# A wait ahead of Pool's weight sums for the second seven-product step of each SwiGLU half-step

**Profiler page.** One profiled execution on the slowest core, in us unless ns is written; L12 is line 12 of the kernel. 1 busy time (PEld: TensorE's weight loads), 2 busy tenths in 40 slices (PEclk: granted clock), 3 DMA queues, 4 the chain that ended last, 5 costly groups with the idle time before them and its releaser, 6 DMA issues.

```text
span 1125.1 us, 20194 instructions
## 1 busy us (share of the span) xinstructions
PE 1088.9 (97%) x8512; PEld 943.1 (84%) x8512; DVE 775.9 (69%) x937; ACT 449.7 (40%) x632; POOL 448.0 (40%) x289
## 2 busy tenths in 40 slices
PE   6899999999999999899999999999999999999997
PEld 5799899988998888777787667888898899989986
DVE  5998479936986566543456377656997489927964
ACT  6543245413444434311223566434443144414432
POOL 0662169505823000313301289523481279307812
PEclk9999999999999999899999999999999999999998
DMA  6234233332323322113102001032233233332322
GB/s 227 75 123 150 75 111 91 134 94 96 103 85 99 107 75 76 38 58 133 39 27 63 27 2 36 22 95 77 74 112 112 82 106 112 115 110 76 103 84 75
DMA packets 34590, 98.45 MB, mean 88 GB/s; under 512 B 3664, under 2 KB 10320, under 8 KB 32848
## 3 DMA queue, kind: packets, MB, share of 16 engines
q1 hardware_dynamic: 34224, 97.26, 26.5%
q10 hardware_dynamic: 288, 0.08, 0.0%
HBM read 95.24 MB, written 2.10 MB: 87 GB/s over the span
## 4 chain that ended last, share of the span: by engine, by line
PE 86%; DVE 8%; ACT 3%; issue 2%; DMA 0%; POOL 0%; DVEq 0%; ACTq 0%
PE bank L593 24%; PE bank L594 24%; PE bank L595 24%; PE bank L2114 3%; PE bank L1900 2%; PE bank L1867 1%; PE bank L1888 1%; DVE hb_lo L717 1%; DVE w_lo L1021 1%; DVE cv L1612 1%; PE bank L2172 1%; DVE w_lo L1098 1%; PE bank L2169 1%; PE bank L1707 1%; DVE x L960 1%
## 5 line engine op out<-in xcount | busy, mean ns | idle before, releaser
L593 PE MATMUL bank<-hb_hi,w_hi 128*128 128x256 f32 x1064 | 295.9, 278 | 6.9 <-DVE w_lo L1021 3.4
L595 PE MATMUL bank<-hb_hi,w_lo 128*128 128x256 f32 x1064 | 295.0, 277 | 0.0
L594 PE MATMUL bank<-hb_lo,w_hi 128*128 128x256 f32 x1064 | 295.0, 277 | 0.0
L593 PEld LDWEIGHTS bank<-hb_hi,w_hi 128*128 128x128 f32 x1064 | 200.7, 189 | 8.9 <-DVE w_lo L1098 4.1
L595 PEld LDWEIGHTS bank<-hb_hi,w_lo 128*128 128x128 f32 x1064 | 200.7, 189 | 0.0
L594 PEld LDWEIGHTS bank<-hb_lo,w_hi 128*128 128x128 f32 x1064 | 200.6, 188 | 0.2
L593 PE MATMUL bank<-act_hi,w_hi 128*128 128x512 f32 (+1 forms) x460 | 180.3, 392 | 10.2 <-DVE w_lo L1034 9.8
L594 PE MATMUL bank<-act_lo,w_hi 128*128 128x512 f32 (+1 forms) x460 | 179.7, 391 | 0.0
L595 PE MATMUL bank<-act_hi,w_lo 128*128 128x512 f32 (+1 forms) x460 | 179.5, 390 | 0.0
L1015 ACT ACTIVATE w_hi<-raw 128x1536 fp32r<-128x1536 f32 (+1 forms) x67 | 108.8, 1623 | 161.6 <-PE bank L595 161.6
L1021 DVE TENSOR_TENSOR w_lo<-raw,w_hi 128x1536 fp32r<-128x1536 f32 (+1 forms) x67 | 159.2, 2376 | 15.9 <-ACT w_hi L1015 15.3
(11 more groups left out here) (312 smaller groups left out, 1718.2 us busy)
## 6 DMA issues: line engine op xcount, KB each, us to landing
raw<-in_gate_up SPq DMA_DIRECT2D x43, 1024.0 KB, 5.4
raw<-in_w_in SPq DMA_DIRECT2D x13, 1024.0 KB, 4.9
raw<-in_down SPq DMA_DIRECT2D x8, 1024.0 KB, 5.2
raw<-in_down SPq DMA_DIRECT2D x16, 512.0 KB, 4.3
raw<-in_down SPq DMA_DIRECT2D x8, 768.0 KB, 4.2
raw<-in_w SPq DMA_DIRECT2D x8, 512.0 KB, 4.0
x<-in_x SPq DMA_DIRECT2D x4, 512.0 KB, 7.5
raw<-in_w_out SPq DMA_DIRECT2D x4, 512.0 KB, 4.6
```

The source lines that it names most:

```text
L593: pe.matmul(out_ap, wh, xh, start=first, stop=False)
L594: pe.matmul(out_ap, wh, xl, start=False, stop=False)
L595: return pe.matmul(out_ap, wl, xh, start=False, stop=last)
```

**Old kernel.**

| what | before |
|---|---|
| time, median of 3 runs | 1126.64 us (1125.02 to 1127.02) |
| profiled execution, its own time | 1126.86 us |
| span of the profiled execution | 1125.1 us |
| PE matmul busy | 1088.9 us (97%) |
| DVE busy | 775.9 us (69%) |
| ACT busy | 449.7 us (40%) |
| Pool busy | 448.0 us (40%) |
| chain that ended last | PE 86%, DVE 8%, ACT 3%, issue 2% |

**Task.**

```python
def rmsnorm(x, w):
    xf = x.astype(jnp.float32)
    y = xf * lax.rsqrt(jnp.mean(xf * xf, axis=-1, keepdims=True) + EPS)
    return (y * w.astype(jnp.float32)).astype(x.dtype)

def swiglu(x, w_gate, w_up, w_down):
    return (jax.nn.silu(x @ w_gate) * (x @ w_up)) @ w_down

# in reference(), D_FF = 2816:
h = rmsnorm(x, ffn1_norm[l])
x = x + 0.5 * swiglu(h, ffn1_w_gate[l], ffn1_w_up[l], ffn1_w_down[l])
...
h = rmsnorm(x, ffn2_norm[l])
x = x + 0.5 * swiglu(h, ffn2_w_gate[l], ffn2_w_up[l], ffn2_w_down[l])
```

**Patch.** Pool does the sums of the first seven-product step as before. Ahead of the five operations of the second one it now waits on the semaphore that DVE raises after each low token block, until the third one of this half-step (hb 1, 0, 3) is made. There are seven such blocks in a half-step, f is 0 or 1, and FFN[f][PLAIN] is the first seven-product step.

```diff
         def pool_ffn(pool, f):
             pool_first_sums(pool, FFN[f][PLAIN])
+            pool.wait_ge(hb_lo_dve, 7 * f + 3)
             pool_first_sums(pool, FFN[f][PLAIN + 1])
             pool.wait_ge(post_done, 5 * FFN[f][PLAIN].n + 1)
             for st in FFN[f][PLAIN + 2:]:
```

**Outcome.** The kernel now needs 0.6% more time.

| what | before | after |
|---|---|---|
| time, median of 7 runs | 1126.01 us (1123.18 to 1127.02) | 1131.81 us (1128.21 to 1136.06) |
| ratio to before, 95% interval | | 1.006 (1.0038 to 1.0081) |
| profiled execution, its own time | 1126.86 us | 1128.21 us |
| its span | 1125.1 us | 1126.4 us |
| DVE busy | 775.9 us | 779.3 us |

The kernel became slower by 5.8 us (1131.81 - 1126.01).

What follows compares the result with a forecast made beforehand. DVE was taken to set the pace where the change acts. The terms summed as 1126.6 + 1.7 (first half-step) + 3.4 (second half-step) = 1131.7 us, range 1127.9 to 1133.6.

Steps and rivals of the forecast that it cites:

- The price of a turn: DVE and Pool both working from SBUF: they take turns, each Pool operation costing DVE 1.1 us.
- The first half-step: Low weight sums and last four low blocks: five turns 5.7 us, less 1.1 and 2.9, last block 1.7 us later.
- PE's wait of 2.62 us for the low weight sums: First half-step: it nearly closes, yet PE starts the third seven-product step 1.7 us later.
- The second half-step: From the low blocks at 807.81 us to PE's start at 815.42: three turns more, 3.4 us later.
- After both places PE shows no wait for long, so nothing gives this back: After the two slowed stretches: the 1.7 and 3.4 us lost stay lost.
- The other side: DVE keeps the port, Pool slips behind low blocks, PE's waits close: 1123.3 us; faster by over 0.2% had chance 0.1.
- the rival: Second seven-product step: sums and ACT's high parts come 8 us later; held-back 32-column run keeps 1130 to 1133 us; no chance given.

**Why the prediction was right.**

**The main cause.** The wait moves five Pool operations, the weight sums of a later step, to where DVE makes the low weight sums and the low token blocks that PE multiplies next, and each of the five holds DVE up by about 1.1 us. The four last low blocks of a half-step took 4.62 us before and 8.96 after. With the same wait and Pool's five operations cut from 512 columns to 32, which leaves out most of these sums, the four blocks took 4.86 us, and the kernel 1119.60 us instead of 1131.81. The wait as such costs nothing that shows.

**The price of a turn: right.** 1.1 us was put for what one Pool operation costs DVE. It was (8.96 - 4.62) / 4 = 1.09 us on the low blocks, and 3.46 - 2.35 = 1.11 on the low weight sums. In these stretches DVE and Pool take turns one by one: of DVE's run of six operations the first, already under way, took 1.22 us, and the other five, one for each Pool operation, 2.30 to 2.32. It is not a strict rule. Earlier in the same execution a Pool operation of 512 columns took 3.11 us (at 36.44 us), while DVE ended one token sum and did the next as well, at 1.22 us each; why it passed over Pool there is not shown. The Trainium skill, in "SBUF — State Buffer", section "SBUF: two separate sides", says that DVE and GpSimd (Pool) share a port pair, an exclusive lock held for a whole instruction, and that a DVE operation with two SBUF inputs takes part in it. The traces agree: an operation of Pool with 32 columns took 1.72 us beside a DVE operation of 1.75 that reads two tensors from SBUF, and 0.25 beside an evacuation from PSUM. And an evacuation from PSUM, with one SBUF input, took its 1.28 us beside a running Pool operation as without one.

**The first half-step: right in kind, 0.5 us too large.** 5.7 us were forecast for five turns, less 1.1 for the one turn there before and 2.9 for DVE's sums of token blocks, which Pool no longer slows: 1.7 us later. Measured were 5.45 (1.11 + 4.34), 1.09 and 3.15 us, so 1.21 later. PE's start of the third seven-product step moved by as much, from 72.90 to 74.12 us. That PE's wait of 2.62 us for the low weight sums would close and bring nothing was right as well. DVE has no break from the low blocks to the third step's low weights, so that the time is DVE's, and PE only waits elsewhere: 0.64, 0.57, 0.59, 0.48, 1.27 and 1.95 us.

**The second half-step: right.** Three turns more, 3.4 us, were forecast, because three of the five Pool operations used to run while DVE waited for ACT or read PSUM. Measured were 3.25 us: four low blocks 4.35 us longer, two earlier ones 1.11 us shorter. With the wait in this half-step alone the kernel took 1129.29 us, 3.81 more than before; in the first alone 1127.33, 1.85 more.

**A term that the sum lacked, and luck.** The prediction had 1131.7 us and the median is 1131.81, closer than its terms are: errors nearly cancel. It started from 1126.6 us, the median of three runs, where seven give 1126.01, so the rise forecast was 5.1 us and the one measured 5.8. The two stretches gave 1.21 + 3.25 = 4.5 us instead of 5.1. In the profiled execution another 1.2 us came after the first half-step's stretch and 0.4 after the second's, where the granted clock fell: to 0.65 (76 to 80 us) after PE had waited 1.95 us, and 1.27 and four times about 0.57 us shortly before, and to 0.81 (826 to 832 us) after a wait of 2.02 us. "After both places PE shows no wait for long, so nothing gives this back" looked at waits only, not at the clock. It is not a constant: with the wait in the first half-step alone PE waited as much there, 1.95 us, and the profiled execution kept a clock of 1.00, while with the wait in the second alone it fell to 0.73 in 826 to 832 us. When it falls, the runs do not settle, so how much of the median's 5.8 us is the clock's stays open.

**The other side, and the rival.** The prediction's way to a faster kernel was that DVE keeps the port and Pool slips behind the low blocks. It does not: there Pool gets every second turn. That the sums simply come too late is not the cause either: in the change ACT has their high parts at 60.32 us (58.31 + 2.01) and DVE turns to them at 62.15, without idle time. When sums of 32 columns were held back still further, behind the seventh low block, the kernel took 1123.32 us, less than the 1125.48 us of the kernel before beside it.

**What to carry to other kernels.**

Before holding work of Pool back, count what DVE does at the new place: against operations that read two tensors from SBUF a Pool operation that takes 1.29 us alone cost DVE about 1.1 us here, against evacuations from PSUM or idle time nothing that shows. A wait that disappears on TensorE is a gain only if the engine that feeds it finishes the next thing sooner too, so follow DVE's row to the next wait that it ends. And compare medians beside a profile: here the profiled span moved by 1.3 us and the median by 5.8, because two executions had different clocks in a part that nobody had touched.

**What the runs showed that was not expected.**

- A Pool operation on 32 columns costs DVE only about 0.06 us: four low blocks took 4.86 us beside such operations and 4.62 without them. Its own row reads up to 1.23 us there and 0.25 beside an evacuation, so most of it is waiting for DVE: what Pool's row shows is not what DVE pays.
- The granted clock differs between executions of the same code. In 640 to 655 us, far from the change, it was 0.66 in one and 0.89 in the other, and together with 380 to 400 us that moved the span by 4.7 us, nearly as much as the change costs.
- The kernel before is itself slowed by these turns. With the wait and only 32 columns of Pool's second sums, so with most of them left out, it fell to 0.9948 of its time (0.9936 to 0.9961), by 5.88 us.
